# Five blocks of the first projection with seven products of quarter blocks

**Trace summary.** How to read it: one execution, slowest core, us unless ns; L and a number is a source line. 1 busy time by engine, 2 the same in 40 slices (tenths; PEclk the granted TensorE clock), 3 DMA queues, 4 the chain that set the end, 5 groups by cost and what they waited for, 6 DMA issues and landing times.

```text
span 1596.6 us, 21615 instructions
## 1 busy us (share of the span) xinstructions
PE 1467.9 (92%) x8479; PEld 979.6 (61%) x8479; DVE 555.1 (35%) x1179; ACT 322.9 (20%) x753; POOL 217.4 (14%) x249
## 2 busy tenths in 40 slices
PE   8999999999988999989999989989999974989990
PEld 7888888875775333357888864448875762323330
DVE  1421244423363111133534336653515174111115
ACT  0111110222041111114100045430223032111112
POOL 0000000000002332222410000000000002343344
PEclk9999899999998999999999999989999995999995
DMA  8211331554566999876368698932435255889845
GB/s 308 77 53 57 132 105 57 207 192 159 203 260 237 356 391 397 330 318 227 110 225 332 235 338 306 369 148 87 183 109 208 106 211 196 354 348 394 330 138 167
DMA packets 86285, 357.74 MB, mean 224 GB/s; under 512 B 23081, under 2 KB 26697, under 8 KB 59681
## 3 DMA queue, kind: packets, MB, share of 16 engines
q1 hardware_dynamic: 51376, 274.41, 45.1%
q0 software_dynamic: 24512, 46.99, 8.8%
q10 hardware_dynamic: 10297, 34.97, 5.5%
HBM read 408.23 MB, written 33.11 MB: 276 GB/s over the span
## 4 chain that ended last, share of the span: by engine, by line
PE 79%; DMA 6%; DVE 6%; issue 3%; ACT 3%; SPq 1%; POOL 1%; ACTq 0%; POOLq 0%; DVEq 0%
PE PS L644 75%; DMA MKV<-in_moe_w_gu,OVR 2%; PE PS L1204 2%; DMA W<-in_fox_v 1%; DVE EX L1285 1%; PE PS L731 1%; DMA W<-in_mem_kt 1%; DMA O<-in_moe_w_down,OVR 1%; DMA W<-y_rows,SLOT 1%; SPq L515 1%; SPq L516 1%; PE PS L1226 1%; ACT X L1959 1%; PE PS L981 0%; POOL W L2433 0%
## 5 line engine op out<-in xcount | busy, mean ns | idle before, releaser
L644 PE MATMUL PS<-X,W 128*128 128x260 f32 x1264 | 290.7, 387 | 10.9 <-DMA W<-in_ab_w_in 6.7
L644 PEld LDWEIGHTS PS<-X,W 128*128 128x128 f32 x1264 | 240.3, 192 | 51.2 <-issue 10.2
L644 PE MATMUL PS<-O,W 128*128 128x260 f32 x1024 | 228.8, 383 | 2.4 <-DVE O L1667 1.6
L644 PEld LDWEIGHTS PS<-O,W 128*128 128x128 f32 x1024 | 193.7, 190 | 36.9 <-issue 3.4
L1897 ACT ACTIVATE BIG<-PS 128x512 f32<-128x512 f32 (+2 forms) x161 | 75.1, 468 | 307.0 <-PE PS L644 208.2
L644 PE MATMUL PS<-W,BIG 128*64 128x512 f32 x512 | 118.4, 616 | 2.0 <-DVE BIG L1800 2.0
L2374 POOL TENSOR_TENSOR SM<-SM,O 128x5 f32<-128x5 f32 x2 | 0.4, 196 | 806.2 <-DVE SM L1745 806.2
L1805 DVE SCALAR_TENSOR_TENSOR BIG<-BIG,SM,PS 128x256 f32<-128x256 f32 x32 | 15.4, 481 | 247.9 <-ACT BIG L2237 247.9
L644 PE MATMUL PS<-MKV,BIG 128*64 128x512 f32 (+1 forms) x384 | 91.4, 525 | 1.4 <-ACT BIG L1897 1.0
L644 PEld LDWEIGHTS PS<-W,BIG 128*64 128x64 f32 x512 | 37.2, 142 | 72.2 <-issue 72.2
L1278 DVE SCALAR_TENSOR_TENSOR X<-X,PS 128x260 f32<-128x260 f32 x64 | 27.1, 424 | 152.6 <-PE PS L644 152.6
(11 more groups left out here) (329 smaller groups left out, 1740.0 us busy)
## 6 DMA issues: line engine op xcount, KB each, us to landing
W<-in_moe_w_gu SPq DMA_DIRECT2D x64, 1024.0 KB, 10.7
TMP<-in_moe_w_down SPq DMA_DIRECT2D x32, 1024.0 KB, 9.7
W<-in_fox_kt SPq DMA_DIRECT2D x64, 512.0 KB, 5.6
W<-in_fox_v SPq DMA_DIRECT2D x64, 512.0 KB, 6.6
W<-in_mem_kt SPq DMA_DIRECT2D x16, 1024.0 KB, 9.0
W<-in_cache_mem_v SPq DMA_DIRECT2D x16, 1024.0 KB, 8.7
y_rows<-BIG ACTq DMA_DIRECT2D x32, 512.0 KB, 8.7
W<-in_mem_wkv SPq DMA_DIRECT2D x13, 1024.0 KB, 4.9
```

The lines of the kernel that those rows point to most:

```text
L644: return nc.tensor.matmul(out, lhsT, rhs, start=start, stop=stop, **kw)
```

**Timings so far.**

| | before |
|---|---|
| median of 3 runs (lowest, highest), us | 1591.64 (1589.5, 1600.02) |
| profiled execution: time, us | 1598.31 |
| profiled execution: span, us | 1596.6 |
| TensorE busy | 1467.9 us, 92% |
| VectorE busy | 555.1 us, 35% |
| ScalarE busy | 322.9 us, 20% |
| TensorE's share of the chain that ended last | 79% |
| mean granted TensorE clock | 0.959 |

**Task.**

```python
def ab_mixer(x, pool_prev, ret_prev, pos0, w_in, w_pool, s_pool, gn_g, w_o):
    h = x @ w_in                      # (T, 1024) @ (1024, 2048)
    u, q, k, v, g = jnp.split(h, [512, 768, 1024, 1536], axis=-1)
    u_ext = jnp.concatenate([pool_prev, u], axis=1)
    a_out = pool_mixer(u_ext, ...)    # trailing windows 2/4/8/16: mean - u, a linear per group of 128, a scale
    q, k = rotary(q), rotary(k)
    ...                               # chunked retention of q, k, v, head norm, times silu(g)
    return jnp.concatenate([a_out, b_out], axis=-1) @ w_o, ...
```

**Modification.** Blocks 1 to 5 of the first projection (tiles 2 to 11) are computed as `fox_in` already is: seven products of quarter blocks in place of eight. Block 0 and blocks 6 and 7 stay. The functions for the sums on VectorE and for ScalarE's partial result take the projection's name and serve both projections; `seven` of TensorE does so too, with its order of products and waits as it was. The order of groups, their banks and the engine that takes them out follow the scheme of `fox_in`. The sums of X are formed while block 0 runs, in parts of `TOK` and `W` that are free at the time. The pooling's work on VectorE (four window sums, the differences of four groups) is cut into five pieces at hooks of their own, and the hooks of rotations, pooling products and key transposes lie at later positions.

```diff
     if kind == "wide":
-        return [(m, h) for m in range(tiles) for h in range(2)]
+        ends = [[(m, h) for m in tile for h in range(2)] for tile in (range(2), range(12, tiles))]
+        return ends[0] + [(2 * b + m, h) for b in range(1, 6) for m, h in ((0, 0), (1, 1), (1, 0), (0, 1))] + ends[1]
...
-    if name == "fox_in" and m >= 2:
+    if name in ("ab_in", "fox_in") and m >= 2:
...
-            if name == "fox_in" and pos >= 4:
+            if name == "fox_in" and pos >= 4 or name == "ab_in" and 4 <= pos < 24:
...
+        def x_sums(start, fourth):
+            x = view(TOK, start, 3, 4, HALF)
+            return x[:, 0], x[:, 1], x[:, 2], fourth
+
+        X_SUMS = {"ab_in": x_sums(1024, view(W[:, 7, 512:2048], 0, 4, HALF)), "fox_in": x_sums(0, view(MKV, 0, 4, HALF))}
+        W_SUMS = {"ab_in": [view(W[:, 5, :], 512 * j, 4, P) for j in range(4)],
+                  "fox_in": [view(MKV, 4 * HALF + 512 * j, 4, P) for j in range(4)]}
+        PARTIAL = {"ab_in": [view(EX, HALF * j, HALF) for j in range(3)],
+                   "fox_in": [view(MKV, 4 * HALF + 2048 + HALF * j, HALF) for j in range(3)]}
         X11, X12 = X[:, 0:4, 0:HALF], X[:, 0:4, HALF:T]
         X21, X22 = X[:, 4:8, 0:HALF], X[:, 4:8, HALF:T]
-        SEVEN = range(1, 12)
-
-        def quarters(b):
-
-            w = Wl[PROJ.slot[PROJ.block0["fox_in"] + b]]
+        SEVEN = {"ab_in": range(1, 6), "fox_in": range(1, 12)}
...
-            proj("ab_in", X, lambda m, h, pos: pe.wait_ge(S("ld_x1"), 16) if pos == 1 else None,
-                 {7: windows, 10: lambda: rotate(0), 11: lambda: rotate(1), 12: lambda: rotate(2), 13: lambda: both(lambda: rotate(3), lambda: mix_pool(0)),
-                  14: lambda: both(lambda: rotate(4), lambda: mix_pool(1)), 15: lambda: both(lambda: rotate(5), lambda: mix_pool(2)),
-                  16: lambda: both(lambda: mix_pool(3)), 17: lambda: rotate(6), 18: lambda: rotate(7),
-                  20: lambda: key_rows(0), 21: lambda: key_rows(1), 22: lambda: key_rows(2), 23: lambda: key_rows(3)}, until=24)
+            hooks = {7: windows, 11: lambda: rotate(0), 13: lambda: rotate(1), 14: lambda: rotate(2),
+                     15: lambda: both(lambda: rotate(3), lambda: mix_pool(0)), 16: lambda: both(lambda: rotate(4), lambda: mix_pool(1)),
+                     17: lambda: both(lambda: rotate(5), lambda: mix_pool(2)), 18: lambda: both(lambda: rotate(6), lambda: mix_pool(3)),
+                     19: lambda: rotate(7), 21: lambda: key_rows(0), 22: lambda: key_rows(1), 23: lambda: both(lambda: key_rows(2), lambda: key_rows(3))}
+            proj("ab_in", X, lambda m, h, pos: pe.wait_ge(S("ld_x1"), 16) if pos == 1 else None, hooks, until=4)
+            for b in SEVEN["ab_in"]:
+                seven("ab_in", b, hooks)
...
+            def x_sums(name):
+                TX1, TX2, TX3, _ = X_SUMS[name]
+                link(V.tensor_tensor(TX1, X12, X11, ALU.subtract))
+                link(V.tensor_tensor(TX2, X22, TX1, ALU.subtract))
+                link(V.tensor_tensor(TX3, X22, X12, ALU.subtract))
+
+            def fourth_sum(name):
+                link(V.tensor_tensor(X_SUMS[name][3], X21, X_SUMS[name][1], ALU.subtract))
+
+            def weight_sum(name, b, j):
+                a11, a12, a21, a22 = quarters(name, b)
+                S1, S2, S3, S4 = W_SUMS[name]
+                if j == 0:
+                    dve.wait_ge(*arrived(PROJ.block0[name] + b))
+                elif j != 2:
+                    dve.wait_ge(S("seven_s"), 4 * nth(name, b) - (3 if j == 1 else 2))
+                out, x, y, op = ((S1, a21, a22, ALU.add), (S2, S1, a11, ALU.subtract),
+                                 (S3, a11, a21, ALU.subtract), (S4, a12, S2, ALU.subtract))[j]
+                V.tensor_tensor(out, x, y, op).then_inc(S("seven_s"), 1)
+
+            def seven(name, b, row, hooks):
+                g0 = PROJ.start[name] + 4 * b
+                o = nth(name, b)
+                P1S, U2S, U3S = PARTIAL[name]
+                c0, c2, c1, _ = [bank(PROJ.bank[g0 + j])[:, 0:HALF] for j in range(4)]
+
+                def put(j, src, part):
+                    g, m, h = PROJ.groups(name)[4 * b + j]
+                    dve.wait_ge(S("proj_acc"), g + 1)
+                    V.tensor_tensor(row(m, h), src, part, ALU.add).then_inc(S("proj_V"), 1)
+
+                def after(pos):
+                    if pos in hooks:
+                        hooks[pos]()
+                dve.wait_ge(S("seven_acc"), 3 * o - 1)
+                dve.wait_ge(S("seven_A"), o)
+                if b > 1:
+                    wait_evac(dve, PROJ.count[g0 - 1])
+                V.tensor_tensor(U2S, c1, P1S, ALU.add).then_inc(S("seven_V"), 1)
+                after(4 * b)
+                dve.wait_ge(S("seven_acc"), 3 * o)
+                V.tensor_tensor(U3S, c1, P1S, ALU.add).then_inc(S("seven_V"), 1)
+                dve.wait_ge(S("seven_V"), 2 * o)
+                put(1, c2, U3S)
+                after(4 * b + 1)
+                if b + 1 in SEVEN[name]:
+                    dve.wait_ge(S("seven_s"), 4 * o)
+                    for j in range(3):
+                        weight_sum(name, b + 1, j)
+                put(2, c1, P1S)
+                after(4 * b + 2)
+                put(3, c2, U2S)
+                if b + 1 in SEVEN[name]:
+                    weight_sum(name, b + 1, 3)
+                after(4 * b + 3)
...
-            def window_sums():
-                wait_out(dve, "ab_in", None, range(4))
-                dve.wait_ge(S("u_pad"), 1)
-                link(V.tensor_tensor(W1[:, :, 1:e_], U[:, :, 1:e_], U[:, :, 0:e_ - 1], ALU.add))
-                link(V.tensor_tensor(W2[:, :, 3:e_], W1[:, 1:4, 3:e_], W1[:, 1:4, 1:e_ - 2], ALU.add))
-                link(V.tensor_tensor(W1[:, 2:4, 7:e_], W2[:, 1:3, 7:e_], W2[:, 1:3, 3:e_ - 4], ALU.add))
-                link(V.tensor_tensor(W2[:, 2, 15:e_], W1[:, 3, 15:e_], W1[:, 3, 7:e_ - 8], ALU.add))
-
-            def differences():
+            def window_sum(step):
+                if step == 0:
+                    wait_out(dve, "ab_in", None, range(4))
+                    dve.wait_ge(S("u_pad"), 1)
+                    link(V.tensor_tensor(W1[:, :, 1:e_], U[:, :, 1:e_], U[:, :, 0:e_ - 1], ALU.add))
+                elif step == 1:
+                    link(V.tensor_tensor(W2[:, :, 3:e_], W1[:, 1:4, 3:e_], W1[:, 1:4, 1:e_ - 2], ALU.add))
+                else:
+                    link(V.tensor_tensor(W1[:, 2:4, 7:e_], W2[:, 1:3, 7:e_], W2[:, 1:3, 3:e_ - 4], ALU.add))
+                    link(V.tensor_tensor(W2[:, 2, 15:e_], W1[:, 3, 15:e_], W1[:, 3, 7:e_ - 8], ALU.add))
+
+            def differences(groups):
                 dve.wait_ge(S("win_acc"), 1)
-                for g in range(4):
+                for g in groups:
                     w = 2 ** (g + 1)
                     V.scalar_tensor_tensor(DIFF[:, g, 16:SEQ], sums[g][:, 32:e_], 1.0 / w, U[:, g, 32:e_], ALU.mult, ALU.subtract)
                     link(V.tensor_tensor(DIFF[:, g, 0:16], sums[g][:, 16:32], cst("rcount")[:, 16 * g:16 * g + 16], ALU.mult))
                     V.tensor_tensor(DIFF[:, g, 0:16], DIFF[:, g, 0:16], U[:, g, 16:32], ALU.subtract)
                     link(V.tensor_tensor(DIFF[:, g, SEQ:T], bank(4)[:, g * NS:(g + 1) * NS], U[:, g, e_:16 + T], ALU.add))
                     last = V.scalar_tensor_tensor(DIFF[:, g, SEQ:T], DIFF[:, g, SEQ:T], 1.0 / w, U[:, g, e_:16 + T], ALU.mult, ALU.subtract)
-                last.then_inc(S("pool_diff"), 1)
+                if g == 3:
+                    last.then_inc(S("pool_diff"), 1)
...
-            evac("ab_in", put_abin, {5: tables, 8: window_sums, 9: differences, 11: lambda: rotate(0), 12: lambda: rotate(1), 13: lambda: rotate(2),
-                                     14: lambda: rotate(3), 15: lambda: rotate(4), 16: lambda: rotate(5), 18: lambda: rotate(6), 19: lambda: rotate(7),
-                                     20: decayed_queries, 21: lambda: key_rows(0), 22: lambda: key_rows(1), 23: lambda: key_rows(2), 24: lambda: key_rows(3)})
+            dve.wait_ge(S("ld_first"), 32)
+            dve.wait_ge(S("ld_x0"), 16)
+            dve.wait_ge(S("ld_x1"), 16)
+            x_sums("ab_in")
+            evac("ab_in", put_abin, until=3)
+            fourth_sum("ab_in")
+            for j in range(4):
+                weight_sum("ab_in", 1, j)
+            g0 = PROJ.start["ab_in"]
+            assert [evac_engine(*PROJ.seq[g0 + n]) for n in range(4)] == ["A", "V", "V", "A"]
+            hooks = {5: tables, 8: lambda: window_sum(0), 9: lambda: window_sum(1), 10: lambda: window_sum(2), 12: lambda: both(lambda: differences((0, 1)), lambda: rotate(0)),
+                     13: lambda: differences((2, 3)), 14: lambda: rotate(1), 15: lambda: rotate(2), 16: lambda: rotate(3), 17: lambda: rotate(4),
+                     18: lambda: rotate(5), 19: lambda: rotate(6), 20: lambda: rotate(7), 21: decayed_queries, 22: lambda: key_rows(0),
```

(85 more changed lines are left out.)

**Predicted.** TensorE was taken to bound the kernel: five changed blocks save 8.8 us, waits give back 2.3, leaving 6.5 us off and 1585 us, between 1579 and 1592. Within 1% had a chance of 0.93.

**Effect.** The kernel now needs 0.5% less time.

| | before | after |
|---|---|---|
| median of 16 runs (lowest, highest), us | 1595.47 (1584.23, 1605.56) | 1586.70 (1579.93, 1593.40) |
| profiled execution: time, us | 1598.31 | 1587.01 |
| profiled execution: span, us | 1596.6 | 1585.3 |
| TensorE busy | 1467.9 us, 92% | 1456.1 us, 92% |
| VectorE busy | 555.1 us, 35% | 577.8 us, 36% |

The change makes the kernel faster by half a per cent: the ratio is 0.995, with a 95% interval from 0.9928 to 0.9971, which of 1595.47 us is 8.0 us (4.6 to 11.5); the two medians themselves lie 8.8 us apart. The kernel before was run along with it, and its median over 16 runs lies 3.8 us above that of the three runs known at the prediction. Ratios and means of runs leave out one run of the kernel before, 1612.19 us beside the last two experiments, which was in a slow state.

What follows compares the result with a forecast made beforehand.

Steps and rivals of the forecast that it cites:

- Each changed block gives 1.75 us, five 8.8: First projection, blocks 1 to 5 on TensorE: each goes from 14.02 to 12.27 us, 8.8 us saved in all.
- VectorE's added sums fit, but it falls behind in blocks 2 and 3, and TensorE waits 1.5 us for a rotation's buffer after block 3: First projection: 4.9 us of sums fit a 12.27 us block, but with pooling and rotations TensorE waits about 1.5 us.
- Under 1 us at the last two key transposes: End of the changed stretch: TensorE waits under 1 us at two key transposes whose hooks now share a place.
- 2.3 us of waits in all: Changed stretch: TensorE's waits for the rotation's buffer and at the key transposes, 2.3 us taken off the 8.8 us.
- Strongest way to the other side, pooling and rotations exposed whole, 1605 us: First projection's handshakes: pooling's 12.9 us and eight rotations of 1.2 us exposed add 13.7 us, giving about 1605 us.
- 6.5 us off the end, as TensorE also leads what follows: Whole kernel: 8.8 us saved less 2.3 us of waits reaches the end, since TensorE also leads after the first projection.
- The price of VectorE's sums: VectorE, each changed block: four weight sums of 0.68 us and five additions of 0.43 us, 4.9 us in all.

Runs made afterwards that it cites:

- the last two experiments: The change with 13 unread matmuls before the first gate group, ratio 0.9971; and the kernel before, unchanged, profiled a second time, 1595.16 us.

**Why the prediction was right.**

The forecast was 1585 us, no more than 1% faster, from 6.5 us of gain; measured are 1586.7 us and 8.0 us (4.6 to 11.5). The main cause is the one it named: TensorE works through the first projection without a gap, and the change leaves 20 of its matmuls out. The changed stage fell from 85.74 to 80.01 us, 5.73 of the 8.0. Where the other 2.3 us come from is not shown.

That 1585 lies so near to 1586.7 is in part luck. The forecast took 6.5 us off a median of three runs, 1591.64; over 16 runs the kernel before has 1595.47, and from there 6.5 us would have given 1589.0. A start that was 3.8 us too low and a gain that was too small partly cancelled.

- *Each changed block gives 1.75 us, five 8.8.* Right. With four matmuls of each of the five blocks left out of the kernel before, and nothing else, the stage took 76.97 us, 8.77 less.
- *VectorE's added sums fit, but it falls behind in blocks 2 and 3, and TensorE waits 1.5 us for a rotation's buffer after block 3.* Right: 1.45 us, at that place. VectorE came from the pooling's differences straight into the next block's sums of weights, and the rotation that frees the bank came behind both.
- *Under 1 us at the last two key transposes.* Right: 0.85.
- *2.3 us of waits in all.* This is the term that was mis-sized: it is 3.1. The prediction names no wait ahead of the first changed block. That block puts its first result in bank 3, which the group that has just ended still holds, so TensorE waits 0.8 us for ScalarE's copy. With the banks of the blocks swapped, the rotation one place later and the last key transpose behind the next group, all three waits went and the stage fell to 76.87 us, which is 3.14 less.
- *Strongest way to the other side, pooling and rotations exposed whole, 1605 us.* Did not come. VectorE was busy 22.7 us longer over the whole kernel, but TensorE waited for it only twice in the stage, which cost 2.3 us; the rest of its lateness fitted in between handshakes.
- *6.5 us off the end, as TensorE also leads what follows.* The lead is carried on whole: from the start of the retention to the sample states, some 50 us behind the stage, the kernel took 50.58 us before and 50.59 after. But the stage gave only 5.7, 0.8 less than forecast, and 2.3 us of the measured 8.0 lie outside it. One candidate is TensorE's clock, which the prediction did not think of. In the retention it fell from 2.4 to 1.2 GHz for some microseconds in seven of eight profiles. That stretch took 26.2 to 27.8 us in the four profiles that reach it at 153 us and 21.1 to 24.4 us in the four that reach it at 144 to 147, whatever kernel it was; with 13 matmuls put ahead of the retention whose result nobody reads (5.7 us), the change too went back to 27.78. The timed runs don't confirm it: the mean granted clock over the whole kernel is 0.9630 in 39 runs of the kernel before and 0.9628 in 26 of the change, where a gain of the size seen in the profiles, 4.6 us, would show as 0.003 more. The interval of the gain also holds the stage's 5.7 us alone, and the times of the kernel with those 13 matmuls (ratio 0.9971, 0.9941 to 1.0002) did not settle it.

That moving the hooks and cutting the pooling bring nothing by themselves is shown: with those alone, the stage took 85.73 us and the ratio was 0.9995 (0.9961 to 1.0028). What the change would cost with the old positions no run shows.

The price of VectorE's sums came from rows of the second projection, 681 to 692 ns for 512 columns, and held (683 ns in the mean of the change's twenty). The Trainium skill, page "VectorE: DVE Perf Modes", section "The TRN2 errata — SBUF-src ops pay a fixed extra latency per instruction", gives 691 ns for this f32 operation with 512 columns, and the traces agree.

**What to carry to other kernels.**

Fewer products on the bounding engine pay in full only where each handshake has slack; walk through the first block of a new scheme too, since its banks still belong to the old one. A wait of 0.6 us in the profile cost 0.8 with tail and restart, so read gaps from start to start. Where single runs spread by more than the gain, measure the changed stage between two instructions of the trace, and then look in what follows for stretches that take another time with the same instructions.

**What the runs showed of the hardware.**

TensorE's clock fell without a pause of the engine. In the stretch of the retention its busy time was 5.00 of 5 us throughout, yet the granted clock went down to 0.50, the level of 1.2 GHz, in seven of eight profiles, during or just behind small matmuls (64 records of 8 rows by 128 columns, 32 records of 2 columns); 32 records of full matmuls then took 9.82 us in place of 7.17, and the falls cost the stretch 1.7 to 6.7 us over the 21.13 us of the profile without one. The Trainium skill, page "TensorE: Matmul & The Clock Gate", section "What's actually happening", says that a gate sets the clock by how busy the array has recently been, to one of two levels, and lists idleness as the cause of the lower one; the two levels agree with the rows here, but the rows show no idle engine before the fall, only small matmuls, so an engine that the profile calls busy can still lose its clock. The same section of the Trainium skill says that what the gate looks at runs freely and does not start anew with the kernel. That one kernel had 21.13 and 22.81 us in two profiles fits that, but the split of the eight profiles by the time of arrival does not follow from it, and no run here shows what makes it.
